# Last norm of a two-block network: the residual loaded in one transfer, ScalarE copies without waits on the additions, stores of tile pairs on two queues

## The edit

The whole residual (8 tiles, 4 MB) is loaded in one transfer into the place of `H_lo`, which nothing reads any more. ScalarE's `x_root` is left out of this boundary. ScalarE copies tiles 0, 1, 2, 3, 4 and 6, VectorE tiles 5 and 7, and VectorE's additions of 5 and 7 stand behind all its scalings. Tiles 0 and 1, and 2 and 3, lie interleaved in `staged` and are stored together in rows of 256 floats; 4 and 6 are stored alone by SyncE, 5 and 7 by ScalarE's queue.

```diff
+        def staged_at(i):
+            if i >= 4:
+                return staged[:, i, :].rearrange("p (k n) -> p k n", k=KT)
+            both = staged[:, i - i % 2:i - i % 2 + 2, :].rearrange("p a n -> p (a n)").rearrange("p (k n) -> p k n", k=KT)
+            return both[:, :, i % 2 * P:i % 2 * P + P]
+
+        def store_out(e, first, last):
+            part = staged[:, first:last + 1, :].rearrange("p a n -> p (a n)").rearrange("p (k n) -> p k n", k=KT)
+            e.dma_start(out_x[:, :, first * P:(last + 1) * P].rearrange("k p n -> p k n"), part).then_inc(q["x_stored"], 16)
+
+        def x_tile(i):
+            return Xs[i % 3][:, :] if pre else f32(H_lo[:, i, :])
...
             elif not pre:
-                for i in range(KT):
-                    wait(e, "h_low" if i % 2 else "h_hi", i // 2 + 1)
-                    e.dma_start(out_x[:, :, i * P:(i + 1) * P].rearrange("k p n -> p k n"), staged[:, i, :].rearrange("p (k n) -> p k n", n=P)).then_inc(q["x_stored"], 16)
-                wait(e, "x_stored", 16 * KT)
+                for first, last, copies in ((0, 1, 2), (2, 3, 4), (4, 4, 5), (6, 6, 6)):
+                    wait(e, "h_hi", copies)
+                    store_out(e, first, last)
+                wait(e, "x_stored", 96)
...
-                for i in range(3):
-                    fetch(e, i)
+                if pre:
+                    for i in range(3):
+                        fetch(e, i)
+                else:
+                    e.dma_start(f32(H_lo[:, :, :]), x_dram[:, :, :].rearrange("k p n -> p k n")).then_inc(q["x0"], 16)
...
                     if n < len(g):
                         y_root(g[n])
-                    if n >= 2:
+                    if pre and n >= 2:
                         x_root(g[n - 2])
             if not pre:
-                for i in range(0, KT, 2):
+                for i in (0, 1, 2, 3, 4, 6):
                     wait(e, "turned", i + 1)
-                    e.activation(staged[:, i, :], pair(i % 4), ACT.Copy).then_inc(q["h_hi"], 1)
+                    e.activation(staged_at(i), pair(i % 4).rearrange("p (k n) -> p k n", k=KT), ACT.Copy).then_inc(q["h_hi"], 1)
+                for i in (5, 7):
+                    wait(e, "h_low", i // 2 - 1)
+                    store_out(e, i, i)
...
                     if i < 4:
                         wait(e, "y_scaled", 5 + i)
                     else:
-                        wait(e, "h_low" if i % 2 else "h_hi", i // 2 - 1)
+                        wait(e, "h_hi", i - 3)
...
                         scale(g[n - 1])
-                        if by_dve(g[n - 1]):
-                            x_add(g[n - 1])
...
             if not pre:
-                for i in range(1, KT, 2):
+                for i in (5, 7):
+                    x_add(i)
+                for i in (5, 7):
                     stage(i)
```

More of the change, by code:

```diff
@@ L397, in boundary @@
             staged = nc.alloc_sbuf_tensor_at(f"{tag}_staged", [P, KT, S], F32, offset=tmp_at)
-        totals = dict(x0=48 if post else 16, x1=48 if post else 16, x2=32 if post else 0, gain=(17 if adds else 16) if post else 0, tile_done=KT - 1 if post else KT, y_tiled=n_post if adds else 0,
+        totals = dict(x0=16 if not pre else 48 if post else 16, x1=0 if not pre else 48 if post else 16, x2=0 if not pre else 32 if post else 0, gain=(17 if adds else 16) if post else 0, tile_done=KT - 1 if post else KT, y_tiled=n_post if adds else 0,
                       squared=n_post + n_pre, y_root=n_post, x_root=n_pre, y_scaled=n_post, x_made=KT if pre else KT - 2, x_made_dve=0 if pre else 2,
-                      inverted=n_pre, turn_ready=n_pre, turned=2 * n_pre or KT, h_hi=2 * n_pre or KT // 2, h_low=2 * n_pre or KT // 2, x_stored=16 * KT)
+                      inverted=n_pre, turn_ready=n_pre, turned=2 * n_pre or KT, h_hi=2 * n_pre or 6, h_low=2 * n_pre or 2, x_stored=16 * KT if pre else 96)
         b = {n: boundary_counts.get(n, 0) for n in totals}
@@ L432, in y_of, with x_fetched @@
             return Y[:, i, :] if adds else pair(out["pair"](i))
+        def staged_at(i):
[8 more added lines that the diff above has]
+            return Xs[i % 3][:, :] if pre else f32(H_lo[:, i, :])
+        def x_fetched(e, i):
+            if pre:
+                wait(e, f"x{i % 3}", 16 * (i // 3 + 1))
+            else:
+                wait(e, "x0", 16)
         def fetch(e, i):
@@ L664, in x_add @@
                 wait(e, "y_scaled", i + 1)
-                wait(e, f"x{i % 3}", 16 * (i // 3 + 1))
-                e.tensor_tensor(Y[:, i, :], Y[:, i, :], Xs[i % 3][:, :], ALU.add).then_inc(q["x_made"], 1)
+                x_fetched(e, i)
+                e.tensor_tensor(Y[:, i, :], Y[:, i, :], x_tile(i), ALU.add).then_inc(q["x_made"], 1)
             def diagonal(i):
@@ L715, in x_add @@
                 wait(e, "y_scaled", i + 1)
-                wait(e, f"x{i % 3}", 16 * (i // 3 + 1))
-                e.tensor_tensor(Y[:, i, :], Y[:, i, :], Xs[i % 3][:, :], ALU.add).then_inc(q["x_made_dve"], 1)
+                x_fetched(e, i)
+                e.tensor_tensor(Y[:, i, :], Y[:, i, :], x_tile(i), ALU.add).then_inc(q["x_made_dve"], 1)
             def turning(i):
@@ L754, in stage @@
                 wait(e, "turned", i + 1)
-                e.tensor_copy(staged[:, i, :], pair(i % 4)).then_inc(q["h_low"], 1)
+                e.tensor_copy(staged_at(i), pair(i % 4).rearrange("p (k n) -> p k n", k=KT)).then_inc(q["h_low"], 1)
             if adds:
```

## What the kernel has to compute

```python
def rmsnorm_2(x, g):
    xf = x.astype(jnp.float32)
    y = xf * lax.rsqrt(jnp.mean(xf * xf, axis=-1, keepdims=True) + NORM_EPS)
    return (y * g.astype(jnp.float32)).astype(x.dtype)

def second_block(x, ...):
    h = x
    for l in range(DEPTH_2):          # DEPTH_2 = 1
        xn = rmsnorm_2(h, norm_pre_g[l])
        ...
        merged = g[..., :D_MODEL] * y_a + g[..., D_MODEL:] * y_b
        h = h + rmsnorm_2(merged @ w_o[l], norm_post_g[l])
    return h

def reference(x, ...):
    x = first_block(x, ...)
    return second_block(x, ...)
```

## Where the time went without the edit

| what | us |
|---|---|
| median of 3 runs | 3601.39 |
| lowest, highest | 3601.29, 3603.22 |
| profiled execution, its own time | 3603.33 |
| its span in the trace | 3601.6 |
| TensorE busy (matmul) | 3401.8 (94%) |
| VectorE busy | 1732.8 (48%) |
| ScalarE busy | 767.0 (21%) |
| GpSimd busy | 1481.7 (41%) |
| stores to `out`: 8 of 512 KB, median from issue to landing | 6.5 |

### Its profile

One profiled execution on the slowest core, in us unless ns is written; L12 is line 12 of the kernel. 1 busy time (PEld: TensorE's weight loads), 2 busy tenths in 40 slices (PEclk: granted clock), 3 DMA queues, 4 the chain that ended last, 5 costly groups with the idle time before them and its releaser, 6 DMA issues.

```text
span 3601.6 us, 39516 instructions
## 1 busy us (share of the span) xinstructions
PE 3401.8 (94%) x15717; PEld 2777.2 (77%) x15717; DVE 1732.8 (48%) x1806; ACT 767.0 (21%) x1122; POOL 1481.7 (41%) x723
## 2 busy tenths in 40 slices
PE   8999889999999999998999999999896999999997
PEld 7777678788888887777888888887775777767786
DVE  3444324433233258776423333258665566565542
ACT  4333322000000043344100000031121223222111
POOL 2211665334334455455443343355743222413264
PEclk9999899999999999999999999999998999999999
DMA  4110032111111131113111111133214110201133
GB/s 149 47 30 27 18 117 88 47 47 47 50 49 47 52 129 41 41 59 129 47 47 52 47 47 47 52 129 88 71 59 125 43 44 23 60 24 50 35 123 105
DMA packets 244366, 227.94 MB, mean 63 GB/s; under 512 B 8940, under 2 KB 206228, under 8 KB 244264
## 3 DMA queue, kind: packets, MB, share of 16 engines
q1 hardware_dynamic: 224480, 180.32, 16.6%
q10 hardware_dynamic: 19784, 46.22, 3.8%
HBM read 188.65 MB, written 33.64 MB: 62 GB/s over the span
## 4 chain that ended last, share of the span: by engine, by line
PE 73%; DVE 12%; issue 5%; POOL 4%; ACT 4%; ACTq 1%; DMA 1%; DVEq 0%; SPq 0%; POOLq 0%
PE ps L357 23%; PE ps L358 22%; PE ps L359 22%; PE ps L587 1%; DVE lru_xc L1599 1%; POOL w_hi L345 1%; POOL Y L666 1%; POOL w_lo L347 1%; PE ps L2406 1%; PE ps L1032 1%; DVE Y L712 1%; ACT b_junk L470 1%; ACTq L2041 1%; DVE ml_st_lo L2634 0%; PE ps L1912 0%
## 5 line engine op out<-in xcount | busy, mean ns | idle before, releaser
L345 POOL TENSOR_TENSOR w_hi<-raw,one_col 128x1024 fp32r<-128x1024 f32 x275 | 544.9, 1981 | 1830.6 <-PE ps L359 1806.7
L357 PE MATMUL ps<-H_hi,w_hi 128*128 128x512 f32 x2720 | 1085.3, 399 | 42.6 <-POOL w_lo L347 7.0
L359 PE MATMUL ps<-H_hi,w_lo 128*128 128x512 f32 x2720 | 1064.5, 391 | 0.0
L358 PE MATMUL ps<-H_lo,w_hi 128*128 128x512 f32 x2720 | 1063.9, 391 | 0.0
L347 POOL TENSOR_TENSOR w_lo<-raw,w_hi 128x1024 fp32r<-128x1024 f32 x275 | 697.5, 2536 | 21.6
L357 PEld LDWEIGHTS ps<-H_hi,w_hi 128*128 128x128 f32 x2720 | 514.0, 189 | 154.1 <-issue 21.7
L359 PEld LDWEIGHTS ps<-H_hi,w_lo 128*128 128x128 f32 x2720 | 513.5, 189 | 108.9
L358 PEld LDWEIGHTS ps<-H_lo,w_hi 128*128 128x128 f32 x2720 | 514.2, 189 | 101.6 <-issue 1.9
L359 PE MATMUL ps<-w_hi,ffn_f_lo 128*128 128x512 f32 x704 | 273.9, 389 | 0.0
L357 PE MATMUL ps<-w_hi,ffn_f_hi 128*128 128x512 f32 x704 | 273.9, 389 | 0.0
L358 PE MATMUL ps<-w_lo,ffn_f_hi 128*128 128x512 f32 x704 | 273.9, 389 | 0.0
(11 more groups left out here) (475 smaller groups left out, 4725.9 us busy)
## 6 DMA issues: line engine op xcount, KB each, us to landing
raw<-in_w_in SPq DMA_DIRECT2D x49, 512.0 KB
raw<-in_ffn_w_gate SPq DMA_DIRECT2D x44, 512.0 KB
raw<-in_ffn_w_up SPq DMA_DIRECT2D x44, 512.0 KB
raw<-in_ffn_w_down SPq DMA_DIRECT2D x44, 512.0 KB
b_X<-x_dram SPq DMA_DIRECT2D x24, 512.0 KB, 5.4
x_dram<-Y SPq DMA_DIRECT2D x24, 512.0 KB, 5.1
raw<-in_ev_w_in SPq DMA_DIRECT2D x17, 512.0 KB
x_dram<-Y ACTq DMA_DIRECT2D x16, 512.0 KB, 3.6
```

The source lines that it names most:

```text
L345: pool.tensor_tensor(w_hi[s][:, :n], raw[s][:, :n], one_col[:, :].broadcast_to([P, n]), ALU.mult).then_inc(split_hi, 1)
L357: pe.matmul(o, l_hi, r_hi, start=first, stop=False)
L358: pe.matmul(o, l_hi, r_lo, start=False, stop=False)
L359: return pe.matmul(o, l_lo, r_hi, start=False, stop=last)
```

## Forecast, written ahead of the run

The output stores were taken to bound the end: a first store 5.75 us earlier (including 0.9 us from the middle) and about 0.4 us from wider rows, together 6.2 us, gave 3595.2 us, range 3592.8 to 3598.6.

## On the chip

Run time stayed within half a per cent, down by 0.24%.

The changed kernel takes 3594.02 us (median of 13 runs, 3591.97 to 3596.43); the kernel before, in runs beside it, 3602.23 us (13 runs, 3599.66 to 3606.2). The ratio is 0.9976, with a 95% interval of 0.9968 to 0.9984: 0.24% faster, some 8 us. The prediction was 3595.2 us and the range held the time; "within 0.2%" was given 0.67 and "faster by more" 0.28. The measured ratio lies in the latter, the less likely of the two, and its interval reaches to both sides of 0.2%.

A forecast was written before the change was run, and what follows sets the result against it.

The forecast's parts named there:

- within 0.2%: Outcome case for the whole kernel: time changes by no more than 0.2%, 7.2 us; chance 0.67.
- faster by more: Outcome case for the whole kernel: a gain beyond 0.2%, 7.2 us, just beyond the predicted sum; chance 0.28.
- The end is set by the stores, which begin late.: Kernel's end: first store issued at 3584.95, then 4.19 MB move at about 285 GB/s without a gap until 3601.6.
- Two waits of ScalarE, 1.66 and 4.32 us, fall away at the end.: Last norm: tile 7's square waits 1.66 us on GpSimd's addition, the first copy 4.32 us on VectorE's; both go.
- 0.9 us of TensorE's waiting in the middle falls away.: Before the second pass: tile 3's square, delayed 1.80 us, left TensorE waiting 0.9 us for a scaling; that should go.
- The first store comes 5.75 us earlier.: Start of the output stores: after tile 7's statistics and two copies, issue near 3579.2, 5.75 us earlier.
- Later tiles come often enough, so the transfer isn't starved.: Output stores: later tiles come every 1 to 2 us, while 1 MB lasts 3.7 us, so no starving.
- Rows of 1 KB give 0.4 us.: Output stores: pairs move in 1 KB rows, judged by the residual's 296 GB/s; half the bytes gain about 0.4 us.
- The residual's burst of 4 MB could hold TensorE back.: Residual load: some 14 us of transfer delays `w_o` chunks and TensorE; time about 3608 us; slower had chance 0.05.

## Looking back

### Why the prediction was right

The main cause of the gain: ScalarE no longer waits for additions, and it copies six of the eight tiles itself, so that the stores, which set the end, begin 5.26 us earlier after the square of tile 4 and are then fed without a hole. Shown by undoing: with ScalarE's waits alone put back into the changed kernel, 1.17 of the 7.63 us between the first square of the last norm and the end were left; with the waits alone taken out of the kernel before (and the residual in one transfer, as that needs), 3.06 us were gained, 1.17 of them ahead of the square of tile 4. The other 3.40 us (7.63 less 1.17 and 3.06) come only when both are there: the release, and the rest of the change, above all the copies moved to ScalarE.

The parts, as they add up from the first square of the last norm to the end (73.97 us before, 66.34 after):

| step, on top of the one above | us | gained |
|---|---|---|
| kernel before | 73.97 | |
| waits out of ScalarE, residual in one transfer | 70.91 | 3.06 |
| VectorE's additions behind its scalings | 69.87 | 1.04 |
| six copies on ScalarE, two stores on its queue | 66.66 | 3.21 |
| tiles 0 to 3 stored in pairs | 66.34 | 0.32 |

Each line is one trace. The part from the square of tile 0 to that of tile 4 repeats well: it is 43.52 us in all five kernels in which ScalarE doesn't wait. The 0.32 us of the pairs is small for two traces, and the medians with pairs and with single tiles, 3594.02 and 3594.41 us, don't tell the two apart.

The copies and the second queue were not parted, so that the 3.21 us belong to the copies is argued, not shown. With single tiles on two queues the time from the first store to the end was 16.67 us, as with one queue before (16.65), and while two queues feed the transfer of the changed kernel it moves at 284 to 292 GB/s, no faster than by one before. That fits the Trainium skill, page "DMA: Bandwidth & Descriptors", section "Issuing engines are not separate DMA queues", by which transfers from different engines share the same DMA engines.

Point by point:

- *The end is set by the stores, which begin late.* Right. In every trace the end follows from when the first store is issued, how fast the bytes move and how long the transfer then stands still.
- *Two waits of ScalarE, 1.66 and 4.32 us, fall away at the end.* Right: both are gone after, and both come back (1.36 and 3.96 us) with the waits alone put back.
- *0.9 us of TensorE's waiting in the middle falls away.* Right, and 0.3 us more: without the pause the same 193 matmuls were also busy 0.3 us less. The stretch lost 1.17 us. With ScalarE's waits put back it was alike: 0.5 us of waiting made this part 0.92 us longer.
- *The first store comes 5.75 us earlier.* By the two traces it was 7.40: 1.17 from the middle, 5.26 from the end, and 0.97 from upstream, which is no part of the change. Without that it is 6.43: besides the 0.3 us above, the statistics and the two copies ran closer together than reckoned (from the square of tile 7 to the first store 3.29 us, and not 3.6).
- *Later tiles come often enough, so the transfer isn't starved.* Right in the outcome, and it is what the change needed beside the release: with only ScalarE's waits taken out and the residual in one transfer, the stores' transfer stood still for more than 3 us. The margin was thinner than the 3.7 us that 1 MB was to last: a pair, 1.05 MB at 347 GB/s, lasts about 3.0 us by an estimate, and with VectorE's additions put back between its scalings the second pair came too late for that and the transfer ran dry for about 1 us.
- *Rows of 1 KB give 0.4 us.* This term was mis-sized: the time from the first store to the end fell by 1.20 us. The rate of longer rows was taken from one slice at 296 GB/s, in which a single 512 KB load got going. That is too low for rows of 4 KB, as in the trace after the 4 MB load of the residual and the chunks of `w_o` beside it moved at 391 to 437 GB/s in full slices; and it is a load and not a store. Averaged over the first 13 full slices, stored rows of 1 KB moved at 331 GB/s and rows of 512 bytes, in the changed kernel with single tiles, at 283. But a pair is issued one copy later, so in all the pairs earned 0.32 us; the sum of the prediction had that delay in the start of the stores.
- *The residual's burst of 4 MB could hold TensorE back.* It did not. It was issued at 3495.83 and took 20.0 us to land, longer than the 14 us of the estimate but still some 14 us ahead of its first use at 3529.82; TensorE was busy for 51.23 of the 51.66 us around it, against 51.20 of 51.63 before.

The sum was 6.2 us, 5.75 and 0.4; in the stretch of the change 7.63 were measured, 6.43 and 1.20. Both terms were too small, and both misses went the same way. Between the medians it was 8.2 us; the 0.6 us beyond the stretch aren't explained, and lie within what the start of the last norm varies from run to run (3526.04 to 3530.09).

### What to carry to other kernels

When a kernel ends in a stream of stores, look for the first store and for holes behind it: the first was worth little here until the second came in time. An engine that waits for another one's result only to keep an order, or to free a buffer, passes that wait on to everything behind it in its own order; move the wait, or give it the buffer, and then look who feeds the next link. Rates of transfers should be read from slices that are full throughout.

### What the runs showed of the hardware

Rows of 512 bytes and of 1 KB do not move alike when stored from on-chip memory to the chip's main memory: 283 against 331 GB/s in the mean of 13 full slices, and 345 to 349 in the slices in which nothing but one pair moved (in the changed kernel with VectorE's additions put back between its scalings). The Trainium skill, page "DMA: Bandwidth & Descriptors", section "Specifications", gives 512 bytes as the least transfer for line rate; here the measurement decides, and 1 KB is faster by a sixth.

VectorE's addition of two 128x1024 float32 tiles from on-chip memory takes longer while GpSimd adds too. Before the change it took 2.12 us; GpSimd's addition ended at 3577.74, so the two ran side by side for the first 1.04 us. First GpSimd, then VectorE:

```profile
3575.35 2.39 POOL L666 TENSOR_TENSOR Y<-Y,b_X 128x1024 f32<-128x1024 f32 x1 [10.80 <-DVE Y L712]
```

```profile
3576.70 2.12 DVE L717 TENSOR_TENSOR Y<-Y,b_X 128x1024 f32<-128x1024 f32 x1
```

In the kernel with ScalarE's waits put back GpSimd had just finished, at 3579.60, and the two additions of VectorE take 2.35 us together, about 1.18 us each:

```profile
3577.25 2.35 POOL L691 TENSOR_TENSOR Y<-Y,H_lo 128x1024 f32<-128x1024 f32 x1 [0.39 <-DVE Y L737]
```

```profile
3579.77 2.35 DVE L742 TENSOR_TENSOR Y<-Y,H_lo 128x1024 f32<-128x1024 f32 x2
```

So before the change VectorE needed 1.08 us after GpSimd had finished, nearly a whole addition: by this estimate it got almost nothing done in the 1.04 us side by side, while GpSimd took no longer (2.39 against 2.35 us). In the changed kernel GpSimd adds until 3578.36, and VectorE's two, from 3577.23 on, take 3.35 together: 1.13 us side by side and 2.22 after. With both of VectorE's additions behind its scalings only one of them meets GpSimd's, where before both did (the second began at 3581.64, while GpSimd added until 3582.65); how much of the gain that is was not measured apart.
